# A gated recurrence whose decays are running block products instead of exponentials of prefix-sum differences

## What was changed

The exponentials of prefix differences are gone. F = exp(ls) is made once per direction and head in the projection stage, and the scaled operands are kept and widened: QF holds the query times the running decay inside its block, KEY the key times it, F the product over each block. A step from blocks of H to blocks of 2H multiplies the keys of one half of each pair by the neighbour block's factor (kk), the queries likewise (qq), and the factors with each other (g_), all on Pool. Levels now run from H = 1 up to 64, so that the last step leaves the keys decayed to the chunk's end and the queries from its start: KD, QD, gam and PRE are not needed.

Both directions share a score matrix: the forward direction fills the part above the diagonal, the backward the part below. A step's left operand XK, copied by ScalarE, has the first halves of the forward keys and the second halves of the backward keys; its right operand is read out of QF in strips. So there are 32 steps, in the order STEPS, in which two heads alternate in part, instead of 64 items; the loop has 40 slots and an attention unit in each of the first 32. All products go to bank 5. AT has one matrix per head. The row sums are added per tile. A head's states of both directions are made together behind its last step.

In the order of the programs: ScalarE has, in a slot, the PTb copies, then XK, then exp of the unit. VectorE has the scaling into ON at slot 36 ahead of `out_lo(0, 3)`, and `out_lo(3, 7)` at slot 37.

```diff
-        NITEM = 8 * 8
-        NSLOT = NITEM + 16
+        STEPS = [(0, 0), (0, 1), (0, 2), (0, 3), (0, 4), (1, 0), (0, 5), (1, 1), (0, 6), (1, 2), (0, 7), (1, 3),
+                 (1, 4), (2, 0), (1, 5), (2, 1), (1, 6), (2, 2), (1, 7), (2, 3),
+                 (2, 4), (3, 0), (2, 5), (3, 1), (2, 6), (3, 2), (2, 7), (3, 3), (3, 4), (3, 5), (3, 6), (3, 7)]
+        UPDATES = [k for k, (_, e) in enumerate(STEPS) if e]
+        LAST = [STEPS.index((hd_, 7)) for hd_ in range(HH)]
+        NSLOT = 40
+        def halves_of(t, i0, hop, H, at_, n):
+            return bass.AP(t, i0 * T + at_, [(8 * T, P), (2 * H, n // (2 * H)), (hop * T + H, 2), (1, H)])
+        def both(t, i0, hop, H, first, same=False):
+            return bass.AP(t, i0 * T + first, [(8 * T, P), (hop, 2), (2 * H, T // (2 * H)), (0 if same else 1, H)])
...
# Pool
+            def widen(k):
+                head, e = STEPS[k]
+                H = 1 << (e - 1)
+                m = UPDATES.index(k)
+                f_, k_, q_ = F[:].tensor, KEY[:].tensor, QF[:].tensor
+                pool.wait_ge(g_mm, k + 1)
+                if m >= 1:
+                    pool.wait_ge(g_uk, m)
+                    pool.wait_ge(g_uq, m)
+                    pool.wait_ge(g_ug, m)
+                kk = both(k_, head, HH * T + H, H, 0)
+                nc.gpsimd.tensor_tensor(kk, kk, both(f_, head, HH * T - H, H, H, True), ALU.mult).then_inc(g_uk, 1)
+                qq = both(q_, head, HH * T + H, H, 0)
+                nc.gpsimd.tensor_tensor(qq, qq, both(f_, head + HH, -(HH * T + H), H, H, True),
+                                        ALU.mult).then_inc(g_uq, 1)
+                pool.wait_ge(g_uq, m + 1)
+                g_ = F[:].rearrange("p (d h) (b two t) -> p d h b two t", d=2, two=2, t=H)[:, :, head, :, :, 0]
+                nc.gpsimd.tensor_tensor(g_[:, :, :, 0], g_[:, :, :, 0], g_[:, :, :, 1], ALU.mult).then_inc(g_ug, 1)
+            window_bias(0)
             for s in range(NSLOT):
+                for hd_ in range(HH):
+                    if s == LAST[hd_] + 5:
+                        pool.wait_ge(g_mse, hd_ + 1)
+                        nc.gpsimd.tensor_tensor(msq[:, 2], msq[:, 1], neg_half[:], ALU.pow).then_inc(g_pow, 1)
+                if s - 1 in UPDATES:
+                    widen(s - 1)
+                if s + 1 < len(UNITS):
+                    window_bias(s + 1)
...
# TensorE: in a slot scores(s), Pb transposes(s - 1), Pb x V (s - 2), then the product of step s
+                if s < NSTEP:
+                    head, e = STEPS[s]
+                    if s >= 1:
+                        pe.wait_ge(g_at, s)
+                    if e == 0:
+                        for c in range(NCH):
+                            w_ = slice(c * P, (c + 1) * P)
+                            nc.tensor.matmul(B_HA[:, w_], KEY[:, head, w_], QBt[:, head, w_], start=True, stop=False)
+                            mm = nc.tensor.matmul(B_HA[:, w_], KEY[:, HH + head, w_], QBt[:, head, w_],
+                                                  start=False, stop=True)
+                    else:
+                        H = 1 << (e - 1)
+                        if e == 1:
+                            pe.wait_ge(g_qf, 2 * (head + 1))
+                        else:
+                            pe.wait_ge(g_uq, updates_to(head, e - 1))
+                        pe.wait_ge(g_xk, UPDATES.index(s) + 1)
+                        for c in range(NCH):
+                            dst = B_HA[:, c * P:(c + 1) * P].rearrange("p (b two t) -> p b two t", two=2, t=H)
+                            mm = nc.tensor.matmul(dst, XK[:, s % 2, c * P:(c + 1) * P],
+                                                  halves_of(QF[:].tensor, head, HH, H, c * CH, CH), start=True, stop=True)
+                    mm.then_inc(g_mm, 1)
+# then: key transposes at LAST + 1, states at LAST + 2, 12 output matmuls at LAST + 3, ON transposes at LAST + 6
...
# ScalarE, projection stage
                     nc.scalar.activation(soft[:], ab[:], ACT.Ln, bias=ones[:, 0:1]).then_inc(z_ln, 1)
+                    act.wait_ge(z_ls, i + 1)
+                    nc.scalar.activation(F[:, i], ls[:, 0:T], ACT.Exp).then_inc(z_f, 1)
# ScalarE, loop: behind the PTb copies of unit s - 1, ahead of exp of unit s
+                if s in UPDATES:
+                    head, e = STEPS[s]
+                    H = 1 << (e - 1)
+                    if e >= 2:
+                        act.wait_ge(g_uk, updates_to(head, e - 1))
+                    if s >= 2:
+                        act.wait_ge(g_mm, s - 1)
+                    nc.scalar.activation(XK[:, s % 2].rearrange("p (b two t) -> p b two t", two=2, t=H),
+                                         halves_of(KEY[:].tensor, head, HH, H, 0, T), ACT.Copy).then_inc(g_xk, 1)
...
# VectorE
-                    for c in range(NCH):
-                        V.tensor_tensor_scan(out=PRE[:, i, c, 1:CH + 1], data0=ones[:], data1=ls[:, c * CH:(c + 1) * CH],
-                                             initial=0.0, op0=ALU.mult, op1=ALU.add)
+            def decay_query(head):
+                V.tensor_tensor(QF[:, head], QBt[:, head], F[:, HH + head], ALU.mult).then_inc(g_qf, 1)
+                V.tensor_tensor(QF[:, HH + head], QBt[:, head], F[:, head], ALU.mult).then_inc(g_qf, 1)
+            decay_query(0)
...
-                        V.tensor_tensor(b[:, :, :, 0:H], r_, v_[:, :, :, 0:H], ALU.subtract)
-                        V.tensor_tensor(b[:, :, :, H:2 * H], v_[:, :, :, H:2 * H], r_, ALU.subtract).then_inc(g_sub, 1)
+                if s in (2, 6, 10):
+                    decay_query((s + 2) // 4)
```

More of the change, by code:

```diff
@@ L786, in _ @@
-                if s >= 21 and (s - 21) % 16 == 0 and (s - 21) // 16 < NT:
-                    t = (s - 21) // 16
-                    pe.wait_ge(n_osb, t + 1)
-                    pe.wait_ge(n_ptl, min(8 * t + 9, len(UNITS)))
-                    for g in range(4):
-                        mm = nc.tensor.transpose(B_PL[:, g * P:(g + 1) * P],
-                                                 Osb[:, 2 * g:2 * g + 2].rearrange("p a b -> p (a b)"), ident[:])
-                    mm.then_inc(n_otr, 1)
@@ L795, in _ @@
-                if s % 2 == 0 and s // 2 < len(UNITS):
-                    w = s // 2
+                if s < len(UNITS):
+                    w = s
                     t, h = UNITS[w]
@@ L806, in _ @@
                                      start=True, stop=True)
-                    nc.tensor.matmul(B_SC[:, 0:TC], q_, KTC[part, h // 2], start=True, stop=True).then_inc(n_s, 1)
-                if (s - 3) % 2 == 0 and 0 <= (s - 3) // 2 < len(UNITS):
-                    w = (s - 3) // 2
+                    if w >= 1:
+                        pe.wait_ge(n_exc, w)
+                    nc.tensor.matmul(B_SC[:, 0:TC], q_, KTC[part, h // 2],
+                                     start=True, stop=True).then_inc(n_s, 1)
+                if 0 <= s - 1 < len(UNITS):
+                    w = s - 1
                     _, nl = window(UNITS[w][0])
@@ L855, in _ @@
-                k = s - 5
-                if 0 <= k < NITEM and k % 8 == 0:
-                    u, e, d, head, i = hg(k)
-                    pe.wait_ge(g_kdt, u + 1)
-                    for c in range(3):
-                        cc = c if d == 0 else 3 - c
-                        mm = nc.tensor.matmul(B_HT[:, c * P:(c + 1) * P], KDT[:, c], VI[:, cc, head * P:(head + 1) * P],
-                                              start=True, stop=True)
-                    mm.then_inc(g_ds, 1)
-                k = s - 10
@@ new lines, in _ @@
+                for t in range(NT):
+                    if s == 8 * t + 9:
+                        dve.wait_ge(n_exp, 8 * (t + 1))
+                        V.reduce_sum(rsum[:, t % 2], sml[:, t % 2], AX.X).then_inc(n_sum, 1)
+                        dve.wait_ge(n_sum, t + 1)
+                        V.reciprocal(rinv[:, t % 2], rsum[:, t % 2]).then_inc(n_inv, 1)
+                    if s == 8 * t + 10:
+                        dve.wait_ge(n_inv, t + 1)
+                        dve.wait_ge(n_pv, 8 * (t + 1))
+                        if t >= 1:
+                            dve.wait_ge(n_otr, t)
+                        V.tensor_tensor(Osb[:], B_O[:].rearrange("p (h d) -> p h d", h=NH),
+                                        rinv[:, t % 2].unsqueeze(2).broadcast_to([P, NH, HD]),
+                                        ALU.mult).then_inc(n_osb, 1)
```

482 lines of the change are left out of this document (192 added, 290 removed).

## What the kernel has to compute

```python
def step(S, xs):
    qc, kc, vc, gc = xs                      # one chunk; gc is log f, the log of the decay
    b = jnp.cumsum(gc, axis=-2)
    diff = b[..., :, None, :] - b[..., None, :, :]
    decay = jnp.exp(jnp.where(causal[:, :, None], diff, -jnp.inf))
    a = jnp.einsum('bhtd,bhsd,bhtsd->bhts', qc, kc, decay)
    o = jnp.einsum('bhts,bhse->bhte', a, vc) + jnp.einsum('bhtd,bhde->bhte', qc * jnp.exp(b), S)
    S_new = (jnp.exp(b_last)[..., None] * S
             + jnp.einsum('bhsd,bhse->bhde', kc * jnp.exp(b_last - b), vc))
```

## Where the time went without the edit

| | |
|---|---|
| median of 3 runs | 1666.38 us (1666.33 to 1666.89) |
| span of the profiled execution, first to last instruction | 1663.5 us |
| what the runs have beyond that span | 2.9 us |
| TensorE, VectorE, ScalarE, Pool busy | 1492.3, 965.9, 582.4, 803.9 us |
| granted TensorE clock, mean | 0.950 of 2.4 GHz |

### Its profile

The page is one execution under the profiler, slowest core; times in us unless marked ns, Lnnn a source line. Parts: engine busy times, 40 slices in busy tenths (PEclk is TensorE's granted clock), DMA queues, the critical chain, the costliest instruction groups (busy, mean ns, idle before and its releaser), DMA issues.

```text
span 1663.5 us, 20070 instructions
## 1 busy us (share of the span) xinstructions
PE 1492.3 (90%) x7052; PEld 1211.3 (73%) x7052; DVE 965.9 (58%) x1202; ACT 582.4 (35%) x988; POOL 803.9 (48%) x482
## 2 busy tenths in 40 slices
PE   8999999889889889999999986686488999999995
PEld 8788888678778668888878854453155788888884
DVE  5555451589888764454443379999797522222224
ACT  1355222445453432223222263343334332332223
POOL 1122233677764444444344566767454544444543
PEclk9999999899999999999999998888779999999998
DMA  9333355000002215445444311010011222222331
GB/s 358 133 108 105 137 173 180 26 1 1 1 1 102 101 63 202 177 179 199 165 155 141 109 51 51 26 50 25 26 50 52 89 101 95 94 101 90 97 92 51
DMA packets 48113, 164.55 MB, mean 99 GB/s; under 512 B 8240, under 2 KB 8496, under 8 KB 47536
## 3 DMA queue, kind: packets, MB, share of 16 engines
q1 hardware_dynamic: 48048, 163.71, 28.1%
HBM read 161.59 MB, written 2.10 MB: 98 GB/s over the span
## 4 chain that ended last, share of the span: by engine, by line
PE 55%; DVE 19%; issue 16%; POOL 5%; DMA 2%; ACT 1%; SPq 1%; DVEq 0%; POOLq 0%; ACTq 0%
PE bank L327 14%; PE bank L328 14%; PE bank L329 14%; POOL wlo L288 5%; DVE RC L1755 3%; DVE chain_b L1755 2%; DVE EX L1561 2%; PE bank L783 1%; DVE XA L1609 1%; DVE AT L1464 1%; DMA cxin<-in_ctxT 1%; DVE EX L1560 1%; PE bank L890 1%; PE bank L892 1%; PE bank L891 1%
## 5 line engine op out<-in xcount | busy, mean ns | idle before, releaser
L288 POOL TENSOR_TENSOR wlo<-raw,whi 128x1024 fp32r<-128x1024 f32 x190 | 467.1, 2461 | 656.6 <-ACT whi L281 656.6
L281 ACT ACTIVATE whi<-raw 128x1024 fp32r<-128x1024 f32 x190 | 200.8, 1060 | 721.0 <-PE bank L329 641.1
L327 PE MATMUL bank<-h_hi,whi 128*128 128x512 f32 x1048 | 416.0, 397 | 13.1 <-POOL wlo L288 13.1
L328 PE MATMUL bank<-h_lo,whi 128*128 128x512 f32 x1048 | 410.5, 392 | 0.0
L329 PE MATMUL bank<-h_hi,wlo 128*128 128x512 f32 x1048 | 410.4, 392 | 0.0
L327 PEld LDWEIGHTS bank<-h_hi,whi 128*128 128x128 f32 x1048 | 198.6, 190 | 56.3 <-issue 11.0
L328 PEld LDWEIGHTS bank<-h_lo,whi 128*128 128x128 f32 x1048 | 198.8, 190 | 41.4 <-issue 1.2
L329 PEld LDWEIGHTS bank<-h_hi,wlo 128*128 128x128 f32 x1048 | 198.3, 189 | 42.0
L1672 DVE TENSOR_TENSOR tb<-tb,bank 128x512 f32<-128x512 f32 x44 | 30.3, 688 | 237.2 <-PE bank L329 217.0
L327 PE MATMUL bank<-A_hi,whi 128*128 128x512 f32 x352 | 137.8, 392 | 1.4 <-POOL wlo L288 1.4
L329 PE MATMUL bank<-A_hi,wlo 128*128 128x512 f32 x352 | 137.7, 391 | 0.0
(11 more groups left out here) (257 smaller groups left out, 2479.5 us busy)
## 6 DMA issues: line engine op xcount, KB each, us to landing
raw<-in_w_up SPq DMA_DIRECT2D x88, 512.0 KB, 3.3
mod_blk<-in_wmod SPq DMA_DIRECT2D x80, 512.0 KB, 3.8
raw<-in_w_in SPq DMA_DIRECT2D x32, 512.0 KB, 3.8
raw<-in_w_dn SPq DMA_DIRECT2D x32, 448.0 KB, 3.3
raw<-in_cv SPq DMA_DIRECT2D x24, 512.0 KB, 3.1
raw<-in_w_dn SPq DMA_DIRECT2D x16, 512.0 KB, 3.5
sc_w<-in_w_sc SPq DMA_DIRECT2D x8, 512.0 KB, 10.3
sh_w<-in_wmod SPq DMA_DIRECT2D x8, 512.0 KB, 10.4
```

Of the source, the lines that this page charges most:

```text
L281: nc.scalar.activation(whi[:, j % 2], raw[:, j], ACT.Copy).then_inc(hi_done, 1)
L288: nc.gpsimd.tensor_tensor(wlo[:, j % 2], raw[:, j], whi[:, j % 2].bitcast(fp32), ALU.subtract).then_inc(lo_done, 1)
L327: nc.tensor.matmul(dst, w_h, rhs_hi[:, kc, 0:cols], start=(first and i == 0), stop=False)
L328: nc.tensor.matmul(dst, w_h, rhs_lo[:, kc, 0:cols], start=False, stop=False)
```

## Measured

The kernel now needs 1.5% less time.

The changed kernel takes 1640.85 us (median; its executions took 1637.46, 1637.83, 1643.87 and 1644.37), the kernel before 1666.36 beside it: a ratio of 0.985, 95% interval 0.9834 to 0.9865. That is 25.5 us or 1.5% faster, where 38 were forecast; the time lies inside the range and 13 us above the predicted one. The profiled execution has a span of 1635.7 us at a mean granted clock of 0.948.

The account below looks back on a forecast made before the run. The prediction took VectorE to set the recurrence loop's pace, TensorE close behind. Loop gain 48.5 us, less 6.3 tail, plus 1 projections, less 5 clock, made 38: 1628 us, range 1606 to 1652.

Parts of the forecast that it names:

- What bound the kernel, and VectorE's relief: Recurrence loop: it went at VectorE's pace, TensorE close behind; relieved, VectorE would be about 60% busy and no longer the bound.
- the 94 us: VectorE work said to go: half subtractions 26.6 + 43.9 us, whole ones 6, rsum additions 17.5.
- The new wait for XK: Widening slots: XK stands behind PTb on ScalarE, 1.5 us where TensorE has 1.06 of V matmuls; products wait some 0.5.
- The third case: Rival, chance 0.12: ScalarE's copies are off the path, slots take 3.8 or 3.3 us, 13 less, 1615.
- The slots: Loop on TensorE: widening slots take 4.3 us with three tiles, 3.85 with two; the loop together 144 us.
- Clock: Loop: gaps of some 0.5 us a slot on TensorE bring stretches at 1.2 GHz; 5 us charged, omitted hops included.
- Pool: Loop: a widening pair costs 2.6 us (3.0 for blocks of 1 and 2), Pool 125 us in all, close behind TensorE.
- the rule on steps: Skill rule that Pool reads with steps over 8 bytes cost half as much again; on the factors alone, 2 us more.
- The break-even of 4.4 us a pair: Pool's widening pair: the change becomes a loss above about 4.4 us (28 x 1.8 = 50, 12 filling Pool's slack).
- Start: Stage start: laid out from 310.2 us, with two decay products of 0.68 first; first widening product ends at about 319.7.
- Tail: After the last product: output ends 9.8 us later, h_lo starts at 13.8 behind ON; 6.3 us given back.
- Projections: Input projections: part of TensorE's 1.04 us standstill for a VectorE sum returns; 1 us gained, between 0 and 2.

Follow-up runs that it names:

- experiment 6: Kernel before the change, with only the two exponential sums of a unit added once per tile instead of unit by unit on VectorE: 1663.57 us, ratio 0.9989.
- experiment 1: Changed kernel with ScalarE copying XK of a slot ahead of that slot's two PTb copies: 1627.78 us, ratio 0.9749 to the kernel before.
- experiment 2: Changed kernel with the products' moving operand and XK read in halves of 64 columns at every level (other scores at levels 1 to 6): 1635.71 us.
- experiment 4: Changed kernel with Pool forming each of the 32 bias sums three times: 1666.63 us, ratio 1.0003 to the kernel before.
- experiment 7: Changed kernel with VectorE's first unit ahead of head 0's decay products and ScalarE's exponential table loaded before the stage: 1636.55 us.
- experiment 8: Changed kernel with filler identity matmuls on TensorE ahead of its waits before the stage and in slots 0 to 4: 1640.64 us.
- experiment 10: Changed kernel with XK ahead of PTb, first unit ahead of decay products, early table load, h_lo of three blocks ahead of last ON, no fillers: 1612.28 us.

## Afterwards

### Why the prediction was right in kind and 13 us off

- **What bound the kernel, and VectorE's relief.** Right as to who gives way: VectorE fell to 49% (60 foretold), and 40 us of such work put back cost nothing. But experiment 6 shows that the 94 us were not all VectorE's own: of the 17.5 for rsum 11.7 moved to the next subtraction. That the loop before went at VectorE's pace, as the prediction reads from the chain of waits, is not shown. It did no harm to the sum, since that was built from TensorE's slots and not from VectorE's savings.
- **The new wait for XK.** Right, and the biggest single thing: 1.63 us from the V matmuls' start to the product, 1.5 forecast; 12.0 us in 25 waits, the 0.5 each that was named. The third case, copies off the path, was priced at 13 less; experiment 1 made it true and measured 13.1. That both agree to 0.1 is luck: the loop gave 14.25, and executions of that kernel differ by 14 us.
- **The slots.** 4.56 and 4.13 measured, 4.3 and 3.85 forecast. The difference is small change in three terms: hops of 0.20 from the V matmuls' start to PTb and 0.15 from XK to the product, where 0.1 in all was reckoned, less 0.11 by which the copies stand closer (0.13 more than forecast for that leg), transposes 0.60 for 0.55, and 1.06 for 1.0 from the product to the scores. By the same terms the stretch from product 6 to 31, head ends and all, comes to 122.2 and took 129.25; the halves of 1 and 2 columns are 2.3 of these 7.0 (experiment 2), the slots the rest (23 x 0.24 = 5.5, so the head ends and waits were reckoned a little high).
- **Clock.** 5 us were charged for stretches at the half clock after scattered gaps in the loop, with 0.1 us of hops a slot. The gaps came (0.5 us in most slots), the stretches didn't: the granted clock from 334 to 476.9 is 1.00. The clock cost at the start instead, where two slots took 6.5 us and a third 4.9: 2.9 to 3.5 us, and up to 9 where the half clock lasted through slot 4 (leg 1-6: 26.4 and 30.8 to 31.8, against 21.9 to 22.9 at full clock). At the end 491.8 to 495.2 ran at the half clock, another 1.5. That these sums come near the 5 charged is luck.
- **Pool.** Right: the pair took 2.48, 2.6 forecast, with 3.0 at blocks of 1 and 2 as forecast; its mean is under the contiguous price. The floor that the prediction set, 1.26 a product, was wrong: from blocks of 8 on they take 1.15 to 1.06. So was the 2 us for the rule on steps, applied to the factors alone: half of its own estimates for them (14.6 in all) is 4 to 7. The factors took 14.9 for 27, as estimated without the rule. Pool had 70% and slack for 28 us more. The 3 us of waits in slots 2 to 4 and at 12, 20 and 28 did not appear as waits of TensorE, which ran slots 2 and 3 at the half clock. The break-even of 4.4 us a pair was sound: experiment 4 adds 64 sums of 0.88, 56.6 us or 2.0 a pair, to 2.48, and lands level with the kernel before (the added work stands in the bias sums, not in the pairs themselves).
- **Start.** The first widening product was laid out to end at 319.7 and ended at 322.17. 1.2 of it is an entry later by as much (308.91, before 307.70); the second decay product takes 1.21 beside Pool's bias sums, not 0.68.
- **Tail.** Output to the end: 10.7 (487.58 - 476.86), 9.8 forecast; h_lo began 14.7 behind the last product (13.8), the pair ended 26.9 behind it (24.4), 1.5 of that by the clock. The step named in the prediction, h_lo behind ON, is real: put ahead, the leg is 1.0 shorter.
- **Projections.** The 1.04 us stop at 121.45 is gone, but no microsecond came of it at the entry. The stretch at the half clock that the prediction puts down to it is still there: 123.89 to 127.30 us before, 123.14 to 126.56 now, with no stop of TensorE over 0.1 us from 110 to 130 us. So a gap of a microsecond wasn't needed for it.

The last product ended at 476.9 where about 464 was named, the first pair of the out projection at 503.8 where 487 was. Summed from the forecast's 488.1 for the pair's end (463.7 + 24.4) to the 503.78 measured: start 2.5, slots 2 to 6 3.6 (clock 2.9), slots 6 to 31 7.0, tail 2.5. That is 15.6; less the 5 already charged and plus the 1 that did not come, 11.6 of the 38 are missing. Of the spans' difference of 27.8, 26.5 stand at the pair's end and 1.3 elsewhere, and the median lies 5.2 above the span where 2.9 was reckoned, since executions of the changed kernel differ by 6.9 us and the profiled one is the fastest of the four.

The term that was mis-sized most is the slot, 0.24 us too short 23 times, 5.5 us of the 15.6. Open is the spread: the entry moves by up to 9 us from one kernel's profile to another's, and how long the half clock lasts at the start differs too; what decides either was not found.

### What to carry to other kernels

When work leaves the bounding engine, lay out one slot of the next engine with every hop measured from a row, and look for the copy that the in-order queue of a lightly loaded engine puts on its path: moving XK two places up was worth half as much as the whole change. Before counting a row as an engine's own work, look at what ran beside it, since a wait for a shared resource passes to the next instruction when the first is removed. And test slack by adding work: three kernels with waste in them told that neither VectorE nor Pool mattered, and from which price on Pool would.

### What was not expected of the hardware

- A one-column addition on VectorE with both operands in SBUF took 148 to 150 ns where it met no Pool instruction and up to 865 where it met one, ending 14 to 22 ns behind it; removed, the subtraction behind it went from 475 to 683 ns.
- TensorE can be busy 12.00 of 12.00 us (322 to 334, changed kernel and experiment 7) and still be granted the half clock, 1.2 GHz, all the while. In experiment 8, where its longest stop from 300 to 330 us was 0.90, it was granted 2.4 GHz throughout. But experiment 10 got the full clock back at 312.4 us behind a stop of 1.69, and experiment 7, with the same stop, did not.
- Matmuls of 32-bit floats that read their moving operand alternately, one element from each of two rows 4 x 2048 bytes apart, took 1.55 instead of 1.13 us for 8 records; in pairs of elements 1.20; from runs of 4 on 1.13. ScalarE's copy of the same pattern took 0.85 and 0.68 instead of 0.63. This agrees with the Trainium skill, SBUF — State Buffer, section Door 1: The DMA port swizzle, whose note puts a price on each step out of a line of 16 bytes, four of these elements.
- The widening products on Pool cost 1.50 us for blocks of 1 and 2 and 1.06 at 64, a factor of 1.4 at most.
